# Six W_in blocks over four parts of K, and five units of w_mod added up on VectorE

## The edit

The first six blocks run over K in four parts of two chunks, and the first 2048 columns of w_mod come in four parts of 512. Each load of these columns is 256 KB and not 512 KB, with pieces of 1 KB and not 2 KB, and a matmul of it has 256 columns and not 512. The first part of W_in loads two K chunks of six blocks. The transposes of the normalised x go by halves of the channels, the first half ahead of the first block. One of the three first warm-up matmuls of 512 columns goes, and so do those of 256, 512 and 256 columns that stood before the first block. In the second group of w_mod units, five of the eight (k = 0 to 4) are multiplied by silu(c) and added up on VectorE, per request, in an accumulator of 128x2048; TensorE adds the sums over the partitions with eight matmuls against a row of ones (`mod_summed`). Buffers move (h32, the first w_mod tiles, the accumulator in the place of the pooling's sums).

```diff
@@ -34,10 +34,11 @@
 SEG_V, SEG_P, SEG_GB, SEG_WB, SEG_U, SEG_GA, SEG_WA, SEG_WO = range(8)
 NBLK = 56
 FIRST = 6
-PART = KC // 2
-H_DIRECT = (0, 1, 4, 5)
-H_VECTOR = (3, 0, 7, 4)
-H_POOL = (2, 1, 6, 5)
+SUMMED = 5
+NPART = 4
+PART = KC // NPART
+WIDE = 128 * PART
...
@@ -80,8 +81,9 @@
         g_a = at("g_a", [128, KC, TOK], f32, 32 * K)
 
         raw = at("raw", [128, 2, KC, 512], f32, SLOT)
-        modraw0 = [at(f"modraw0_{i}", [128, 2, 2, 512], f32, o)
-                   for i, o in enumerate([2 * SLOT + 8 * K * j for j in range(4)] + [32 * K, 40 * K] + [SLOT + 32 * K, SLOT + 40 * K])]
+        modraw0 = [[at(f"modraw0_{part}_{i}", [128, 2, 2, WIDE], f32, o) for i, o in enumerate(places)] for part, places in enumerate((
+            [SLOT + 32 * K + 4 * K * j for j in range(4)], [S0 + 9728 + 12544 + 4 * K * j for j in range(4)],
+            [2 * SLOT + j * K for j in (8, 12, 24, 28)], [32 * K + 4 * K * j for j in range(4)]))]
         m_b = at("m_b", [128, KC, TOK], f32, SLOT + 32 * K)
         modraw = at("modraw", [128, 2, 4, 512], f32, SLOT + 32 * K)
...
@@ -385,11 +389,11 @@
             return w_mod[0, kc * 128:kc * 128 + 128, r * 2048:r * 2048 + 2048].rearrange("p (j n) -> p j n", j=4)
 
         def first_mod_source(part, kc):
-            return w_mod[0, 128 * kc:128 * kc + 128, 0:2048].rearrange("p (v f n) -> p v f n", v=2, f=2)[:, :, part, :]
-
-        def halves_of_chunks(tiles, turn):
-
-            first = PART * (turn // 2 % 2)
+            return w_mod[0, 128 * kc:128 * kc + 128, 0:2048].rearrange("p (v f n) -> p v f n", v=2, f=NPART)[:, :, part, :]
+
+        def part_of_chunks(tiles, turn):
+
+            first = PART * (turn // 2 % NPART)
             return tiles[turn % 2][:, first:first + PART, :]
...
@@ -439,29 +443,31 @@
         def _(sp):
             def load_unit(u):
                 if u >= 2:
-                    sp.wait_ge(dve_wlo, FIRST + 4 * (u - 1))
+                    sp.wait_ge(dve_wlo, BEFORE + 4 * (u - 1))
                 sp.dma_start(raw[:, u % 2, :, :], unit_source(u)).then_inc(s_w[u % 2], 16)
 
             def load_mod(m):
-                sp.wait_ge(pe_mod, m - 1)
+                sp.wait_ge(pe_mod, 2 if m < KC + 2 else m - 1)
                 sp.dma_start(modraw[:, m % 2, :, :], mod_source(m)).then_inc(s_m[m % 2], 16)
 
             for r, x in enumerate((x_prompt, x_sample)):
                 sp.dma_start(xin[:, 2 * r:2 * r + 2, :], x[0, :, :].rearrange("(i p) d -> p i d", p=128)).then_inc(s_x[r], 16)
-            for part in range(2):
+            for part in range(NPART):
                 for kc in range(KC):
-                    m = 4 * part + kc // 2
-                    landed = s_m0[4 + kc // 4 if part else kc // 2]
-                    sp.dma_start(modraw0[m][:, kc % 2, :, :], first_mod_source(part, kc)).then_inc(landed, 16)
+                    landed = s_m0[part + 1 if part else kc // 4]
+                    sp.dma_start(modraw0[part][kc // 2][:, kc % 2, :, :], first_mod_source(part, kc)).then_inc(landed, 16)
                 chunks = slice(PART * part, PART * part + PART)
                 if part == 0:
                     for c in range(2):
                         cols = slice(256 * c, 256 * c + 256)
                         sp.dma_start(raw[:, 0, chunks, cols], unit_source(0)[:, chunks, cols]).then_inc(s_wpre[c], 16)
-                    sp.dma_start(raw[:, 1, chunks, :], unit_source(1)[:, chunks, :]).then_inc(s_wpre[2], 16)
+                    sp.dma_start(raw[:, 1, chunks, 0:256], unit_source(1)[:, chunks, 0:256]).then_inc(s_wpre[1], 16)
                 else:
                     for u in range(2):
-                        sp.dma_start(raw[:, u, chunks, :], unit_source(u)[:, chunks, :]).then_inc(s_w[u], 16)
+                        landed = {1: s_m0[5], 2: s_wpre[2], 3: s_w[u]}[part]
+                        sp.dma_start(raw[:, u, chunks, :], unit_source(u)[:, chunks, :]).then_inc(landed, 16)
+                if part == 1:
+                    sp.dma_start(raw[:, 1, 0:PART, 256:512], unit_source(1)[:, 0:PART, 256:512]).then_inc(s_m0[5], 16)
             for k in range(16):
...
@@ gpsimd @@
             for j in range(4):
                 for r in range(REQ):
                     pool.dma_start(modrow[32 * j + r:32 * j + r + 1, 1:3, :],
                                    b_mod[0:1, :].rearrange("a (g j n) -> a g j n", g=3, j=4)[:, 1:3, j, :]).then_inc(s_bmod, 16)
-            for kc in H_POOL:
+            for kc in range(1, KC, 2):
+                if kc == 1:
+                    pool.wait_ge(act_nt, TILES - 1)
+                    pool.wait_ge(dve_n, TILES + 1)
+                elif kc == KC // 2 + 1:
+                    pool.wait_ge(act_nt, 2 * TILES - 1)
                 pool.wait_ge(dve_col, 2 * (kc // PART) + 2)
                 for r in range(REQ):
                     half = slice(SEQ * r, SEQ * r + SEQ)
...
+                if n == 0:
+                    pool.wait_ge(pe_modcol, 5)
                 for k in range(1, g + 2):
...
@@ tensor @@
+            def mod_unit(src, kc, first):
                 for j in range(4):
-                    x = mm(MOD[32 * j:32 * j + 32, :], silu_c[:, kc, :], src[:, j, :], start=(kc == 0), stop=(kc == KC - 1))
+                    x = mm(MOD[32 * j:32 * j + 32, :], silu_c[:, kc, :], src[:, j, :], start=first, stop=(kc == KC - 1))
                 x.then_inc(pe_mod, 1)
+
+            def mod_summed():
+
+                pe.wait_ge(pe_mod, KC + SUMMED)
+                for r in range(REQ):
+                    for j in range(4):
+                        x = mm(MOD[32 * j:32 * j + 32, :], one_row[:, r, :], mod_acc[:, r, 512 * j:512 * j + 512], start=(r == 0), stop=False)
+                x.then_inc(pe_modcol, 1)
 
             def keep_clock(w):
                 mm(B[4][:, 0:w], ident, cst[:, 0:w])
 
-            def first_mod_unit(part, q):
+            def first_mod_units(part, first, last):
                 if part == 0:
-                    pe.wait_ge(s_m0[q], 32)
+                    pe.wait_ge(s_m0[first // 2], 64)
                 else:
-                    pe.wait_ge(s_m0[4 + q // 2], 64)
-                for k in range(2):
-                    for v in range(2):
-                        j = 2 * v + k
-                        x = mm(MOD[32 * j:32 * j + 32, :], silu_c[:, 2 * q + k, :], modraw0[4 * part + q][:, k, v, :], start=(q == 0), stop=(q == 3))
-                x.then_inc(pe_mod, 1)
+                    pe.wait_ge(s_m0[part + 1], 128)
+                for q in range(first, last):
+                    for k in range(2):
+                        for v in range(2):
+                            j = 2 * v + k
+                            x = mm(MOD[32 * j:32 * j + 32, 0:WIDE], silu_c[:, 2 * q + k, :], modraw0[part][q][:, k, v, :], start=(q == 0), stop=(q == 3))
+                    if q % 2 == 1:
+                        x.then_inc(pe_mod, 1)
 
             def first_mod_columns(part):
                 pe.wait_ge(dve_row0, part + 1)
-                for k in range(4):
+                if part:
+                    pe.wait_ge(dve_col, 2 * part - 1)
+                for k in range(PART):
                     x = pe.transpose(COL[:, 128 * k:128 * k + 128], modrow_first[:, part, 128 * k:128 * k + 128], ident)
                 x.then_inc(pe_modcol, 1)
 
-            for _ in range(3):
-                keep_clock(512)
+            keep_clock(512)
+            keep_clock(512)
             pe.wait_ge(act_pro, 1)
 
-            def n_columns(i):
-                pe.wait_ge(dve_n, i + 1)
-                if i >= 2:
-                    pe.wait_ge(act_nt, 2 * (i - 1))
-                for kc in range(KC):
-                    bank = B[2 * (i % 2) + kc // 4]
-                    x = pe.transpose(bank[:, 128 * (kc % 4):128 * (kc % 4) + 128], xin[:, i, 128 * kc:128 * kc + 128], ident)
+            def n_columns(i, hb):
+
+                bank = B[i if hb == 0 else (4, 5, 0, 1)[i]]
+                if hb == 0:
+                    pe.wait_ge(dve_n, i + 1)
+                elif i >= 2:
+                    pe.wait_ge(act_nt, i - 1)
+                for k in range(4):
+                    first = 512 * hb + 128 * k
+                    x = pe.transpose(bank[:, 128 * k:128 * k + 128], xin[:, i, first:first + 128], ident)
                 x.then_inc(pe_xt, 1)
 
-            first_mod_unit(0, 0)
-            n_columns(0)
-            n_columns(1)
-            first_mod_unit(0, 1)
-            n_columns(2)
-            n_columns(3)
-            first_mod_unit(0, 2)
-            first_mod_unit(0, 3)
-            keep_clock(256)
-            pe.wait_ge(act_nt, 2 * TILES)
+            first_mod_units(0, 0, 2)
+            n_columns(0, 0)
+            n_columns(1, 0)
+            first_mod_units(0, 2, 4)
+            n_columns(2, 0)
             pe.wait_ge(dve_pro, 1)
             first_mod_columns(0)
-            keep_clock(512)
-            keep_clock(256)
+            n_columns(3, 0)
+            for i in range(TILES):
```

(245 more changed lines are left out.)

## The computation

```python
mod = (silu(c) @ w_mod + b_mod).reshape(B, 6, 1, D)      # w_mod (1024, 6144)
shift1, scale1, gate1, shift2, scale2, gate2 = ...       # the six slices of mod
h = layer_norm(x) * (1 + scale1) + shift1
z = h @ w_in + b_in                                      # w_in (1024, 5120): u | v | p | gates
t = token_mixer(z, ...)                                  # gating, pooling, w_branch_a, w_branch_b, w_out
x = ln_affine(ALPHA * x + gate1 * t)
h = layer_norm(x) * (1 + scale2) + shift2
f = hier_moe(h)                                          # 32 experts, top 2, SwiGLU
x = ln_affine(ALPHA * x + gate2 * f)
```

## Baseline

| | |
|---|---|
| median of three runs | 945.98 us |
| the profiled execution, its own time | 942.63 us |
| its span | 940.9 us |
| TensorE busy (PE) | 897.1 us, 95% |
| VectorE busy (DVE) | 381.0 us, 40% |
| ScalarE busy (ACT) | 243.1 us, 26% |
| GpSimd busy (POOL) | 118.1 us, 13% |
| read from HBM | 275.81 MB |

### One profiled run, no edit

The page is one execution under the profiler, slowest core; times in us unless marked ns, Lnnn a source line. Parts: engine busy times, 40 slices in busy tenths (PEclk is TensorE's granted clock), DMA queues, the critical chain, the costliest instruction groups (busy, mean ns, idle before and its releaser), DMA issues. The chain is left out here.

```text
span 940.9 us, 12139 instructions
## 1 busy us (share of the span) xinstructions
PE 897.1 (95%) x4420; PEld 547.3 (58%) x4420; DVE 381.0 (40%) x657; ACT 243.1 (26%) x360; POOL 118.1 (13%) x149
## 2 busy tenths in 40 slices
PE   5999999999999999999999999998998999999894
PEld 2677767888888888787544444444444344444331
DVE  5543434565344236798622322222122132321346
ACT  3342335331333225446410111011011101110113
POOL 3130556000001000000000000000000100000041
PEclk9999999999999999999999999999999999999997
DMA  9975676274665623908999999999999999999993
GB/s 341 363 246 191 224 269 224 90 267 179 222 225 153 183 90 101 300 1 367 399 384 419 427 426 426 426 427 427 429 426 425 424 387 428 429 427 427 422 412 122
DMA packets 51291, 295.32 MB, mean 314 GB/s; under 512 B 5438, under 2 KB 6558, under 8 KB 35986
## 3 DMA queue, kind: packets, MB, share of 16 engines
q1 hardware_dynamic: 40784, 263.47, 69.9%
q0 software_dynamic: 9952, 29.80, 9.4%
q10 hardware_dynamic: 482, 1.13, 0.3%
HBM read 275.81 MB, written 22.83 MB: 317 GB/s over the span
## 5 line engine op out<-in xcount | busy, mean ns | idle before, releaser
L716 PE MATMUL banks<-down_w,hid_t 128*64 128x512 f32 x512 | 119.7, 610 | 11.9 <-issue 10.9
L716 PE MATMUL banks<-h_hi,w_hi 128*128 128x512 f32 x320 | 125.0, 391 | 0.5 <-ACT h_hi L1398 0.5
L716 PE MATMUL banks<-h_lo,w_hi 128*128 128x512 f32 x320 | 125.2, 398 | 0.0
L716 PE MATMUL banks<-h_hi,w_lo 128*128 128x512 f32 x320 | 124.8, 390 | 0.0
L716 PE MATMUL banks<-up_w,x_by_expert 128*64 128x512 f32 x256 | 112.6, 593 | 0.0
L716 PE MATMUL banks<-gate_w,x_by_expert 128*64 128x512 f32 x256 | 112.5, 592 | 0.0
L716 PE MATMUL banks<-up_w,x_by_pair 128*64 128x512 f32 x240 | 105.4, 592 | 0.0
L716 PE MATMUL banks<-gate_w,x_by_pair 128*64 128x512 f32 x240 | 105.4, 592 | 0.0
L1615 ACT ACTIVATE sg_hid<-banks 64x512 f32<-64x512 f32 x33 | 19.5, 592 | 313.8 <-PE banks L716 313.8
L2177 DVE TENSOR_TENSOR sg_hid<-banks,sg_hid 64x512 f32<-64x512 f32 x32 | 22.2, 694 | 177.9 <-ACT sg_hid L1615 177.9
L685 POOL DMA_INDIRECT round_y<-yout,store_row x30 | 31.0, 1034 | 461.5 <-DVE yout L2300 448.7
(11 more groups left out here) (331 smaller groups left out, 1314.7 us busy)
## 6 DMA issues: line engine op xcount, KB each, us to landing
down_w<-in_w_exp_down SPq DMA_DIRECT2D x29, 2048.0 KB, 20.5
gate_w<-in_w_exp_gate SPq DMA_DIRECT2D x28, 2048.0 KB, 18.5
up_w<-in_w_exp_up SPq DMA_DIRECT2D x28, 2048.0 KB, 22.9
modraw<-in_w_mod SPq DMA_DIRECT2D x16, 1024.0 KB, 4.9
raw<-in_w_in SPq DMA_DIRECT2D x8, 2048.0 KB, 9.7
round_y<-zrow POOLq DMA_DIRECT2D x6, 2048.0 KB, 7.6
modraw<-in_w_mod SPq DMA_DIRECT2D x16, 512.0 KB, 11.4
down_w<-in_w_exp_down SPq DMA_DIRECT2D x6, 1024.0 KB, 14.8
```

The lines of the kernel that those rows point to most:

```text
L716: return pe.matmul(out, lhsT, rhs, start=start, stop=stop, skip_group_check=True)
```

## Expected

TensorE was taken to bound the kernel where the change acts. Savings of 8.1 us, less the costs of narrower matmuls, seams and VectorE additions, came to about 4.5 us net and a forecast of 941.5 us, range 936 to 948.

## Timing with the edit

About level: a run takes 0.45% more time than it did.

The changed kernel takes 948.43 us (median of 20 runs, 945.54 to 951.16) against 942.89 us for the kernel before in the same comparison (941.81 to 948.05). The ratio over all runs is 1.0045, 95% interval 1.0035 to 1.0055, which is 4.2 us slower; the two medians lie 5.5 us apart, since single runs of either kernel scatter by some 6 us. The profiled execution has a span of 947.5 us.

The account below looks back on a forecast made before the run.

Parts of the forecast that it names:

- 2.9 us sooner for the parts: Head: 4.9 us saved on TensorE, less about 1 us for half-width matmuls and about 1 us at four seams.
- 1.7 us sooner for the additions: w_mod units moved to VectorE: 3.2 us net saved on TensorE, less about 1.5 us of wait.
- the head gets shorter: Before the first block: warm-up matmuls and waits go from TensorE, together 4.9 us, most of it there.
- the 4.9 us to be saved there: Head, TensorE: 1.83 us of a warm-up matmul, 0.70 and 1.46 us of others, waits of 0.36 and 0.51 us.
- the matmuls of half the width and the four seams: Head and its four seams: more, narrower w_mod matmuls cost about 1 us, a tighter scale, h and low-part chain about 1 us.
- a predicted 21: First block on TensorE: its start moves from 27.16 us to about 21 us, half of that put off, not saved.
- The rival named in the prediction: Slow 1 KB loads and narrow matmuls dear by 7 us make TensorE wait at seams, about 950 us; chance of slower 0.12.
- the additions cost only 1.5 us of wait, at the first two: Last part: the first two VectorE additions stand ahead of the third block's split, about 1.5 us of wait.
- the 2 us or more of the estimate: VectorE: each of the first two additions, as 2048 columns, takes 2 us or more.
- a lead in the head moves the end by as much: TensorE, busy nearly always from 10 us to the dense part's end: what it saves before moves the end equally.
- The clock was taken as full throughout: Dense part: TensorE is busy nearly all the time from 10 us on, at the full clock.

Follow-up runs that it names:

- the parts alone: Changed kernel with the five w_mod units back on TensorE, so only the four parts of K are left; 943.54 us, ratio 0.9994 to the kernel before.
- the additions alone: Kernel before, in two parts of K, with the five w_mod units added up on VectorE as in the change; 947.05 us, ratio 1.0032.

## Afterwards

### Why the prediction was wrong

The prediction was 941.5 us in a range of 936 to 948, a gain of about 4.5 us. The kernel became 4.2 us slower (ratio 1.0045), or 5.5 us between the medians (948.43 against 942.89 us). The prediction started from 945.98 us for the kernel before, the median of three runs. From the 942.89 us of the comparison its sum would have given 938.4 us, so the miss is 10 us and not 7.

The main cause: TensorE waits 9.6 us between 55 and 83 us for the low parts of W_in (the difference of a weight and its rounded high part; the operation of VectorE that computes it is called a split here), because VectorE, in its order, has additions of w_mod ahead of the splits, and because some of these additions wait for loads that come no earlier than before. The waits bring a lower clock for two blocks, 3.1 us more. The sum at one mark, the first w_mod unit of the p blocks (92.85 us before, 98.20 us after, 5.35 us later), in three steps:

- the four parts alone, with 1.7 MB (w_pool, b_spatial and the router's weights, on GpSimd's queue) issued after the v blocks and so less to load between 54 and 80 us: mark at 88.45 us, 4.40 us sooner;
- the additions added to that: 92.72 us, 4.27 us later. Their waits are 5.7 us and the clock costs 1.6 us, and the five units that TensorE no longer does give back about 3.1 us;
- the 1.7 MB back in their place, which is the change: 98.20 us, 5.48 us later.

So the additions (4.3 us net) and the loads that do not come earlier (5.5 us) weigh about the same. Blocks and units are counted from 0 below; a unit is 1 MB of w_mod.

In whole times: the parts alone took 943.54 us (ratio 0.9994), the additions alone 947.05 us (1.0032); with the lighter loads the parts alone took 938.30 us (0.9948) and the whole change 942.26 us (0.9977). The additions alone waited for two more units behind the mark, and their dense part ended 5.4 us later for 3.3 us at the mark.

Against this the prediction had, net, 2.9 us sooner for the parts, 1.7 us sooner for the additions, and nothing for the loads behind the head. Of the 10 us between its sum and the 5.35 us measured, the additions are 6.0 and the loads 5.5, and the parts did 1.5 us better.

Point by point:

- That the head gets shorter held, and by more than was forecast: of the 4.9 us to be saved there 4.40 reached the mark, so the matmuls of half the width and the four seams, priced at 1 us each, cost about 0.5 together. The first block starts at 20.57 us for a predicted 21, no seam of the parts waits, and the parts by themselves are worth 0.5% once nothing holds them up (938.30 us). The rival named in the prediction, slow small loads and dear narrow matmuls, cost nothing that shows: the loads did move at 347 to 359 GB/s from 10 to 40 us for 376 to 386 before, but no part waited for them, and matmuls of 256 columns took half the time of those of 512 (32 in 1.93 us, 16 in 1.92).
- That the additions cost only 1.5 us of wait, at the first two, was the step that failed. That wait measured 0.20 us. The waits come with the eight others, which the prediction put at nothing without a reason: a block of the last part leaves TensorE under 2 us of work, and VectorE's round with an addition is 3.2 us. With these eight cut to 16 of 2048 columns, and the rest of the change in place, the mark came 5.7 us sooner. VectorE is only 40% busy over the kernel before, but what counts is the round of one block after the blocks were made shorter: with the two parts of the kernel before, the same additions brought only 0.68 and 0.30 us of wait for low parts in these blocks, and then 3.63 us behind an addition that waited for its unit. The two multiplications took 1.28 and 1.60 us, less than the 2 us or more of the estimate, and each of the eight that add 2.34 us.
- That a lead in the head moves the end by as much failed too, for its sum has nothing for the loads behind the head. The two buffers of w_mod units come free only as the units are used, so the DMA engines idle from 50 to 54 us, and then 7.5 MB come between 54 and 80 us with the engines 90% or more busy in most of it. The kernel before has the same 7.5 MB in that stretch, but TensorE came to unit 2 only at 71.54 us and waited for no load. With the parts alone TensorE came to it at 67 us and waited 3.28 us for it, and then 0.33 us for unit 3, and one block at the lower clock took 7.1 us.
- The clock was taken as full throughout. The granted clock was 1.00 up to 70 us, then 0.82 and 0.75 in the two stretches of 4 us from 70 to 78 us, 0.60 from 82 to 86 us, after TensorE had been busy for 2.06 us in each of the two stretches of 4 us ahead of 70 us, and for 2.04 us in the one ahead of 82 us. Blocks took 7.1 us for 5.6. With useless matmuls in the waits the clock stayed at 1.00, the mark came 2.9 us sooner, and the kernel took 945.50 us. The Trainium skill, "TensorE: Matmul & The Clock Gate", section "HAM oscillation — how this bites in real kernels", tells of a kernel whose waits for DMA throttle the clock, so that the matmuls behind them start slow. The trace agrees in the effect, with the 7.1 us for 5.6, but not in the size of the waits: those of that kernel are longer, and here none ahead of the first fall was longer than 2.34 us.

The windows of the changed kernel that show it (PE, PEld, DVE, ACT, POOL busy, clock, DMA, GB/s):

```profile
66.00:70.00 4.00, 2.06 (x10) 1.54 (x10) 4.00 (x4) 1.23 (x3) 0.00 (x0) 1.00 1.04 291
70.00:74.00 4.00, 2.56 (x9) 2.04 (x10) 1.94 (x3) 0.79 (x1) 0.00 (x0) 0.82 1.04 362
74.00:78.00 4.00, 4.00 (x15) 3.26 (x14) 0.00 (x0) 0.00 (x0) 0.00 (x0) 0.75 0.89 366
78.00:82.00 4.00, 2.04 (x16) 1.63 (x14) 2.72 (x2) 1.63 (x2) 0.00 (x0) 1.00 0.18 78
82.00:86.00 4.00, 3.13 (x8) 2.49 (x9) 3.90 (x4) 0.00 (x0) 0.00 (x0) 0.60 0.00 0
```

VectorE is busy for all 4.00 us of the first of them, in a kernel in which the profile has it busy for 43%.

What stays open is how much of the last 5.48 us is the late unit itself and how much the way in which late loads and VectorE's order add up: with the heavier loads the additions cost 3.8 us at the mark (98.20 less 94.43), with the lighter ones 4.3 us, so the two costs about add. That the 1.7 MB act through the late units is read from the traces and from their times to land (11.9 us for 6.5, below); no run held only the units back.

### What to carry to other kernels

Work moved to an engine with spare time costs nothing only if it fits between that engine's own deadlines: compare the round of one step on both engines, after the change, and put the moved work behind what the other engine needs next (this order was not run here). A lead gained early is kept only if the loads that follow can come earlier too; where buffers release them, count the bytes between their release and their use, and move out of that stretch what is needed later (here 1.7 MB of another queue, worth 5.5 us with the additions and 6.0 us without them at the mark).

### What was not expected of the hardware

- Loads from GpSimd's queue took more of the DMA engines' time than their bytes would say: with the four parts alone, between 54 and 80 us, 2.26 MB of it took 37.7% of the time of the 16 engines and 4.96 MB of SyncE's queue 50.6%, which by an estimate from these shares is about 230 and 377 GB/s. The Trainium skill, "DMA: Bandwidth & Descriptors", section "Queues, rings and completion order", states that each DMA engine takes turns between the queue rows that have work for it; the traces fit that, in that 1 MB units landed 11.9 us after their issue beside these loads (median) and 6.5 us without most of them.
- The clock fell without any single long wait. Waits of 1.2, 1.1, 2.3 and 1.9 us, with about 2 us of work between them, came ahead of 0.82 and 0.75 in the stretches of 4 us from 70 to 78 us.
- fp32 work of 128x2048 on VectorE took 1.28 and 1.60 us as a product with a scalar, but 2.34 us as a product and sum with a second tensor.
